# Weighted sums of gathered expert rows as four 64x64 matmuls for every slot, with a ring of seven rows in place of ten

## The chip, the cores and the metric

One core of one Trainium2 chip runs the kernel. The metric is device time in microseconds; the time before is 4205.59 us, the median of three runs (4201.82 to 4214.69).

## The reference, cut to what matters

The program is one step of a streaming encoder: projections and three kinds of attention for 1024 prompt tokens and 8 x 16 sample tokens, then a layer of product-key experts. The change touches the expert layer alone:

```python
def peer_block(xb, w_q, pk_keys, u_tab, v_tab):
    ...
    best, flat = lax.top_k(cand, PEER_TOPK)
    ...
    idx = e1 * PEER_NKEYS + e2
    g = jax.nn.softmax(best, axis=-1)
    a = jax.nn.gelu(jnp.einsum('thkd,td->thk', u_tab[idx], xb))
    return jnp.einsum('thk,thkd->td', (g * a).astype(xb.dtype), v_tab[idx])
```

Each of the 1152 tokens picks 8 heads x 16 = 128 experts. Of each it reads a row u (1024 floats) for a dot product with the token and a row v (1024 floats) that goes into a weighted sum; x1, the token's stream before the layer, is added at the end. All is float32.

## The kernel before, in words

**Tiles and slots.** `project` and `attend` fill the first 1050 us. `experts` (L1081) takes nine tiles of 128 tokens (`NT`), one token to a partition. A tile has 128 slots; slot j is one expert of each of the 128 tokens. The host lays u and v side by side, so one indirect DMA fetches 128 rows of 8 KB, 1 MB, into one place of `ring`, which has `RING` = 10 places.

**The path of a slot.** GpSimd issues the gather of slot j into place j % 10 (L1322). VectorE multiplies the u half with the token's row, which lies in PSUM, and sums it into `hid` (L1717). Slots go on in pairs (`BATCH` = 2). ScalarE applies the gelu (L1524), scales by the softmax weight (L1531) and writes a diagonal matrix of the 128 weights into one of four places of `diag` (L1540). TensorE multiplies that diagonal with the v half, in two matmuls of 128x512, into two banks of PSUM, `acc` (L1443), and counts `pe_done`. GpSimd waits for that count and issues the gather of slot j + 10 into the same place (L1344).

**The side path.** In the second half of the first five tiles, four or three of eight slots (`SIDES`, `SIDE_AT`, `sided`) take another way: ScalarE scales the v half in the ring (L1545), and GpSimd adds it to `side` (L1333), a buffer that holds x1 of the tile, loaded from a scratch in DRAM by SP (`load_rows`, L1279). These are 240 of the 1152 slots; 912 go to TensorE. `finish` (L1681) adds `acc` to `side`, and SP stores it as the output (L1300, L1310). For the last group of tiles x1 isn't in the scratch; `finish` takes it from `o_x1`, where the front left it.

**The front.** Beside the slots, the next tiles are prepared in groups, (0, 1), (2, 3, 4) and (5, 6, 7, 8) (`Front`, L976): gates (L1366), output products (L1376, L1391), norm and transposes (L1401), queries (L1414), scores (L1428), with their weights streamed from DRAM in blocks of 768 KB or 1 MB by SP (L1221). `PACES` (L1048) says how many steps of the front each engine takes after each pair of slots; the order is fixed on every queue. The last group's front ends before tile 5 begins. VectorE's part of the front ranks scores (`top`, L1565 to L1602), three pieces a head; for tiles that don't start a group the pieces follow every other pair (`RANKED`). So on every engine the work of slots and of the front alternates in one queue.

```python
for j in range(ALL):
    if sided(j):
        add(j)
    if j + RING < ALL:
        if sided(j):
            pool.wait_ge(side_done, by_side(j))
        else:
            pool.wait_ge(pe_done, by_pe(j))
        gather(j + RING)
```

Of the kernel before, what the change touches and what calls it, by code (L numbers as in the profile page):

```python
# [43 lines left out]
RING = 10  # L44
# [4 lines left out]
SIDES = (4, 4, 3, 3, 3, 0, 0, 0, 0)  # L49
PLAIN = SLOTS // 2  # L50
SIDE_AT = {0: (), 3: (1, 3, 6), 4: (1, 3, 5, 7)}


def host_constants():

    i = np.arange(P)
    k, q = i[:, None], i[None, :]
    ident = np.eye(P)
    tri = -(k >= q).astype(float)
    negones = -np.ones((P, P))  # L60
# [12 lines left out]
    iota = np.tile(np.arange(TOPK), (P, 1))  # L73
    small = np.concatenate([ident, tri, negones, mask_p, mask_s, iota], axis=1).astype(np.float32)
    wide = np.concatenate([bias(dist, ok_p), bias(dist_s, ok_s)], axis=1).astype(np.float32)
    return small, wide


CW = 5 * P + TOPK
# [983 lines left out]
def sided(j):
    return j >= PLAIN and j % 8 in SIDE_AT[SIDES[j // SLOTS]]


ALL = NT * SLOTS
SIDE_UPTO = [0]
for _j in range(ALL):
    SIDE_UPTO.append(SIDE_UPTO[-1] + sided(_j))  # L1070


def by_side(j):
    return SIDE_UPTO[j + 1]


def by_pe(j):
    return j + 1 - SIDE_UPTO[j + 1]


def experts(nc, A, S, hT_d, o_d):  # L1081

    ident, ps = S["const"][:, 0:P], S["ps"]
    iota = S["const"][:, 5 * P:5 * P + TOPK]
    NMAX = max(len(x) for x in GROUPS)
# [3 lines left out]
    with ExitStack() as ctx:  # L1089
# [3 lines left out]
        diag = sb("diag", [P, 4, P])  # L1093
# [42 lines left out]
        side_done = sem("side_done")  # L1136
# [4 lines left out]
        scaled = sem("scaled")  # L1141
# [70 lines left out]
        def _(sp):  # L1212
# [10 lines left out]
            def front(f):  # L1223
                g, n = f.g, f.n
                for tau in range(f.steps):
# [53 lines left out]
            def load_rows(m):  # L1279
                f = FRONTS[GROUP_OF[m]]  # L1280
                if f.by_scratch(m - f.base):
                    sp.wait_ge(xn_out[f.g], 16 * f.n_scratch)
                    sp.wait_ge(x_taken, m)
                    sp.dma_start(xrow[:, :], xn_d[m]).then_inc(x_in, 16)
                if f.final:
                    return
                sp.wait_ge(x1_out[f.g], 16 * f.n)
                if m >= 2:
                    sp.wait_ge(y_out[m % 2], 16 * (m // 2))
                sp.dma_start(side[:, m % 2], x1_d[m]).then_inc(side_in[m % 2], 16)  # L1290
# [4 lines left out]
            for m in range(NT):  # L1295
                for q in range(NB):
                    advance(1 + m * NB + q)
                    if q == 3 and m:
                        sp.wait_ge(y_ready, m)
                        sp.dma_start(YS[m - 1], side[:, (m - 1) % 2]).then_inc(y_out[(m - 1) % 2], 16)  # L1300
# [8 lines left out]
            sp.wait_ge(y_ready, NT)  # L1309
            sp.dma_start(YS[ST], side[:, ST % 2]).then_inc(y_out[ST % 2], 16)  # L1310
            sp.wait_ge(y_out[0], 16 * 5)
            sp.wait_ge(y_out[1], 16 * 4)

        @block.gpsimd
        def _(pool):
# [10 lines left out]
            def add(j):  # L1326
                m = j // SLOTS
                n = by_side(j)
                pool.wait_ge(scaled, n)
                if n > 1:  # L1330
                    pool.wait_ge(side_done, n - 1)
                pool.wait_ge(side_in[m % 2], 16 * (m // 2 + 1))
                nc.gpsimd.tensor_tensor(side[:, m % 2], side[:, m % 2], ring[:, j % RING, DM:2 * DM], ALU.add).then_inc(side_done, 1)  # L1333

            for j in range(RING):
                gather(j)
            for j in range(ALL):
                if sided(j):
                    add(j)
                if j + RING < ALL:  # L1340
                    if sided(j):
                        pool.wait_ge(side_done, by_side(j))
                    else:
                        pool.wait_ge(pe_done, by_pe(j))  # L1344
                    gather(j + RING)

        @block.tensor
        def _(pe):
# [86 lines left out]
            def accumulate(m, q):  # L1435
# [21 lines left out]
        def _(act):  # L1457
# [62 lines left out]
            for m in range(NT):  # L1520
                for q in range(NB):
# [12 lines left out]
                    for j in range(m * SLOTS + q * BATCH, m * SLOTS + (q + 1) * BATCH):  # L1534
                        if sided(j):
                            continue
                        d = by_pe(j) - 1
                        if d >= 4:
                            act.wait_ge(pe_done, d - 3)
                        last = nc.scalar.activation(diag[:, d % 4, :], ident, ACT.Copy, scale=wgt[:, j % SLOTS:j % SLOTS + 1])  # L1540
                    last.then_inc(diags, 1)
                    for j in range(m * SLOTS + q * BATCH, m * SLOTS + (q + 1) * BATCH):
                        if sided(j):
                            v = ring[:, j % RING, DM:2 * DM]
                            nc.scalar.activation(v, v, ACT.Copy, scale=wgt[:, j % SLOTS:j % SLOTS + 1]).then_inc(scaled, 1)  # L1545
# [10 lines left out]
        def _(dve):  # L1556
# [124 lines left out]
            def finish(m):  # L1681
                last = m * SLOTS + SLOTS - 1
# [3 lines left out]
                f = FRONTS[GROUP_OF[m]]  # L1686
                if f.final:
                    dve.wait_ge(y_out[m % 2], 16 * (m // 2))
                    x1 = x1_of(f, m - f.base)
                else:  # L1690
                    dve.wait_ge(side_in[m % 2], 16 * (m // 2 + 1))
                    x1 = side[:, m % 2]
                nc.vector.tensor_tensor(side[:, m % 2], acc.rearrange("p a n -> p (a n)"), x1, ALU.add).then_inc(y_ready, 1)
# [130 lines left out]
```

## Time and profile before

| | |
|---|---|
| median of the runs | 4205.59 us (4201.82 to 4214.69) |
| span of the profiled execution | 4212.5 us |
| TensorE busy | 3563.6 us, 85% |
| VectorE busy | 2570.1 us, 61% |
| GpSimd busy | 1673.5 us, 40% |
| ScalarE busy | 1487.6 us, 35% |
| moved by DMA | 1394.51 MB, 1208.03 MB of it by the gathers |

The profiled execution's span, from its first to its last instruction, is its own time as far as the profile shows it; it lies 6.9 us above the median, within the range of the runs. PE is TensorE, DVE VectorE, ACT ScalarE, POOL GpSimd, SP SyncE. A float32 matmul stands in the trace as two records, each with its weight load. A row of a group gives count, busy time and mean of one in ns, then the idle time ahead of it and what ended that. Matmuls overlap, so the mean of one is longer than busy time over count.

### The profile page before, as it was taken

Reading aid. Unit: us, or ns where it says so; the run is one execution under the profiler, and the core shown is the slowest. Engines: PE = TensorE matmul, PEld = TensorE weight load, DVE = VectorE, ACT = ScalarE, POOL = GpSimd, SP = SyncE. Lnnn points to the kernel's source line nnn. Section 1 sums busy time; section 2 is a strip of 40 time slices with the busy share of each in tenths; the row PEclk is TensorE's granted clock in tenths of the full one; section 3 lists DMA queues with packets and bytes.
Section 4 is the critical chain, followed back from the end, with each engine's and each line's share of the span. In section 5 each row is a group of like instructions: output and inputs, shape, how many; then the busy total and the mean of one; then the engine's idle time right before and its main releaser. Section 6 shows DMA issues by size and latency. Waiting matters only on the chain.

```text
span 4212.5 us, 35633 instructions
## 1 busy us (share of the span) xinstructions
PE 3563.6 (85%) x11097; PEld 1824.6 (43%) x11097; DVE 2570.1 (61%) x5586; ACT 1487.6 (35%) x3959; POOL 1673.5 (40%) x1407
## 2 busy tenths in 40 slices
PE   8999999899889988768988878986777777787777
PEld 4545665588545454323333344442333332333222
DVE  2131456612868866958777875786775776776444
ACT  2111457611334435343443335443232233223222
POOL 0000000000337667576766667666333333333332
PEclk9999889999999999879999989998989999999999
DMA  4302320044999999899999999999999999999998
GB/s 139 113 20 71 117 71 21 21 155 151 418 418 415 419 412 420 320 421 421 421 420 420 414 416 414 421 405 418 421 421 421 417 416 415 417 413 418 421 422 348
DMA packets 238014, 1394.51 MB, mean 331 GB/s; under 512 B 25840, under 2 KB 53744, under 8 KB 84976
## 3 DMA queue, kind: packets, MB, share of 16 engines
q0 software_dynamic: 165888, 1208.03, 69.5%
q1 hardware_dynamic: 71936, 184.21, 12.0%
q8 instruction: 87, 1.43, 0.1%
q14 instruction: 103, 0.84, 0.1%
HBM read 1364.36 MB, written 28.70 MB: 331 GB/s over the span
## 4 chain that ended last, share of the span: by engine, by line
DMA 24%; PE 17%; POOL 16%; DVE 11%; issue 9%; ACT 2%; POOLq 0%; SPq 0%; DVEq 0%; ACTq 0%
DMA ring<-in_experts_dram,idx 24%; PE ps L1443 9%; POOL side L1333 9%; POOL ring L1322 7%; DVE ring L1717 4%; PE ps L1414 3%; PE ps L1366 2%; PE ps L1391 1%; PE ps L1376 1%; ACT diag L1540 1%; DVE hot L1598 1%; DVE cand L1583 1%; DVE hot L1594 1%; DVE idx L1602 1%; ACT wgt L1531 1%
## 5 line engine op out<-in xcount | busy, mean ns | idle before, releaser
L1443 PE MATMUL ps<-ring,diag 128*128 128x512 f32 x3648 | 1816.9, 643 | 568.9 <-ACT diag L1540 555.8
L1322 POOL DMA_INDIRECT ring<-in_experts_dram,idx x1152 | 1100.7, 955 | 2043.1 <-PE ps L1443 1285.4
L1717 DVE CUSTOM_DVE_ANT_0 ring<-ring,ps 128x1024 f32<-128x1024 f32 x1152 | 1382.8, 1219 | 766.8 <-DMA ring<-in_experts_dram,idx 751.1
L1443 PEld LDWEIGHTS ps<-ring,diag 128*128 128x128 f32 x3648 | 714.5, 203 | 1582.9 <-ACT diag L1540 809.3
L1524 ACT ACTIVATE act_<-hid 128x2 f32<-128x2 f32 x576 | 117.1, 203 | 1803.4 <-DVE hid L1717 1801.8
L1333 POOL TENSOR_TENSOR side<-side,ring 128x1024 f32<-128x1024 f32 x240 | 566.9, 2362 | 55.5 <-ACT ring L1545 50.8
L1366 PE MATMUL ps<-shared 128*128 128x256 f32 (+2 forms) x1152 | 401.0, 495 | 4.5 <-PEq L536 4.5
L1540 ACT ACTIVATE diag<-const,wgt 128x128 f32<-128x128 f32 x912 | 329.8, 396 | 19.4 <-PE ps L1443 0.5
L1366 PEld LDWEIGHTS ps<-shared 128*128 128x128 f32 x1152 | 225.1, 196 | 172.6 <-issue 117.4
L316 PE MATMUL ps<-shared,hT 128*128 128x512 f32 (+1 forms) x720 | 285.4, 552 | 1.8 <-DVE mhT L430 1.3
L1531 ACT ACTIVATE wgt<-act_,gw 128x1 f32<-128x1 f32 x1152 | 276.7, 287 | 20.6 <-ACT act_ L1524 0.4
L1545 ACT ACTIVATE ring<-ring,wgt 128x1024 f32<-128x1024 f32 x240 | 271.9, 1133 | 0.0
L1414 PE MATMUL ps<-shared 128*128 128x256 f32 (+2 forms) x768 | 261.5, 488 | 1.2 <-ACT shared L1486 1.2
L1376 PE MATMUL ps<-o_x,shared 128*128 128x256 f32 (+2 forms) x576 | 204.1, 491 | 0.1
L1414 PEld LDWEIGHTS ps<-shared 128*128 128x128 f32 x768 | 146.5, 191 | 115.8 <-issue 83.3
L316 PEld LDWEIGHTS ps<-shared,hT 128*128 128x128 f32 x720 | 134.6, 191 | 131.6 <-issue 125.3
L906 DVE SCALAR_TENSOR_TENSOR sps<-ps,za 128x512 f32<-128x512 f32 x76 | 52.3, 688 | 205.9 <-ACT za L872 205.9
L668 POOL MEMSET shared<- 128x4096 f32 x1 | 3.5, 3516 | 411.9 <-POOLq L88 411.9
L1376 PEld LDWEIGHTS ps<-o_x,shared 128*128 128x128 f32 x576 | 110.9, 193 | 84.7 <-issue 60.1
L1391 PE MATMUL ps<-shared,mixn 128*128 128x256 f32 x576 | 129.9, 382 | 1.6 <-DVE mixn L1648 1.6
L441 DVE TENSOR_REDUCE nrm<-shared 128x4 f32<-128x512 f32 (+2 forms) x29 | 16.3, 562 | 179.7 <-ACT shared L367 179.7
L683 PE MATMUL ps<-sps,const 128*128 128x512 f32 x152 | 96.7, 721 | 32.5 <-DVE sps L912 17.9
(181 smaller groups left out, 2854.8 us busy)
## 6 DMA issues: line engine op xcount, KB each, us to landing
shared<-in_w_gate_o_dram SPq DMA_DIRECT2D x72, 768.0 KB
shared<-in_w_q_dram SPq DMA_DIRECT2D x24, 1024.0 KB
ring<-in_experts_dram,idx POOLq DMA_INDIRECT x1152
shared<-in_w_out_dram SPq DMA_DIRECT2D x12, 1024.0 KB
shared<-in_w_in_dram SPq DMA_DIRECT2D x5, 2048.0 KB, 8.1
o_x<-o_scratch SPq DMA_DIRECT2D x9, 768.0 KB
hT_scratch<-hT SPq DMA_DIRECT2D x9, 512.0 KB, 6.6
shared<-hT_scratch SPq DMA_DIRECT2D x9, 512.0 KB
```

The lines of the kernel that those rows point to most:

```text
L316: last = nc.tensor.matmul(ps[:, bank(u), 0:n], src[:, k, t * P:(t + 1) * P], w[:, c % 2, k, 0:n], start=(k == 0), stop=(k == KC - 1))
L1322: i = nc.gpsimd.indirect_dma_start(out=ring[:, j % RING, :], out_offset=None, in_=A["experts"], in_offset=bass.IndirectOffsetOnAxis(ap=idx ...
L1333: nc.gpsimd.tensor_tensor(side[:, m % 2], side[:, m % 2], ring[:, j % RING, DM:2 * DM], ALU.add).then_inc(side_done, 1)
L1366: last = nc.tensor.matmul(ps[:, 4 + u % 2, 0:N].rearrange("p (i t) -> p i t", t=P), w[:, k * P:(k + 1) * P], hx[:, 0:n, k, :], start=(k == ...
L1376: last = nc.tensor.matmul(ps[:, 6 + u % 2, 0:N].rearrange("p (i t) -> p i t", t=P), w[:, k * P:(k + 1) * P], o[:, 0:n, b, k - KC, :], star ...
L1391: last = nc.tensor.matmul(ps[:, 4 + x % 4, 0:2 * P], mixn[:, k * N + i * P:k * N + (i + 1) * P], w[:, k * 2 * P:(k + 1) * 2 * P], start=(k ...
L1414: last = nc.tensor.matmul(ps[:, 4 + x % 2, 0:N].rearrange("p (i t) -> p i t", t=P), w[:, c:c + P], hx[:, 0:n, k, :], start=(k == 0), stop= ...
L1443: last = nc.tensor.matmul(acc[:, h, :], diag[:, (by_pe(j) - 1) % 4, :], ring[:, j % RING, DM + h * HB:DM + (h + 1) * HB], start=(j % SLOTS ...
L1531: last = nc.scalar.activation(wgt[:, i:i + 1], act_[:, i:i + 1], ACT.Copy, scale=gw[:, m % 2, i:i + 1])
L1540: last = nc.scalar.activation(diag[:, d % 4, :], ident, ACT.Copy, scale=wgt[:, j % SLOTS:j % SLOTS + 1])
L1545: nc.scalar.activation(v, v, ACT.Copy, scale=wgt[:, j % SLOTS:j % SLOTS + 1]).then_inc(scaled, 1)
L1717: last = nc.vector.tensor_tensor_reduce(out=u, in0=u, in1=xp, scale=1.0, scalar=0.0, op0=ALU.mult, op1=ALU.add, accum_out=hid[:, j % SLOTS ...
```

## The change

All 1152 slots go to TensorE. A slot's diagonal is cut to the two 64x64 blocks that hold its weights: `diag` is 64 columns wide, built from `ident2`, two unit matrices of 64 one above the other. A slot takes four matmuls of 64x64 by 512: row half r and column half h of the v row, with output to partitions half r in bank 0 and to the other half (r ^ h) in bank 1, so that the four take the four quarters of the array. The second half of the columns therefore lies with its token halves exchanged; x1 is loaded and the output stored in three DMAs each that undo it. The side path with its semaphores goes, `side` stays as x1's and the output's buffer, x1 of the last group goes through the scratch as well, and `RING` is 7.

```diff
-RING = 10
+RING = 7
-SIDES = (4, 4, 3, 3, 3, 0, 0, 0, 0)
-PLAIN = SLOTS // 2
-SIDE_AT = {0: (), 3: (1, 3, 6), 4: (1, 3, 5, 7)}
+HALF = P // 2
...
+    ident2 = np.concatenate([np.eye(HALF)] * 2)
...
-CW = 5 * P + TOPK
+CW = 5 * P + TOPK + HALF
...
+ROWS = (slice(0, HALF), slice(HALF, P))
...
-        diag = sb("diag", [P, 4, P])
+        diag = sb("diag", [P, 4, HALF])
...
-                        if not f.final:
-                            sp.wait_ge(resid, f.outs0 + 3 * n + i + 1)
-                            sp.dma_start(x1_d[f.base + i], x1_of(f, i)).then_inc(x1_out[g], 16)
+                        sp.wait_ge(resid, f.outs0 + 3 * n + i + 1)
+                        sp.dma_start(x1_d[f.base + i], x1_of(f, i)).then_inc(x1_out[g], 16)
...
-                if f.final:
-                    return
                 sp.wait_ge(x1_out[f.g], 16 * f.n)
                 if m >= 2:
-                    sp.wait_ge(y_out[m % 2], 16 * (m // 2))
-                sp.dma_start(side[:, m % 2], x1_d[m]).then_inc(side_in[m % 2], 16)
+                    sp.wait_ge(y_out[m % 2], 48 * (m // 2))
+                sp.dma_start(side[:, m % 2, 0:HB], x1_d[m, :, 0:HB]).then_inc(side_in[m % 2], 16)
+                for r in range(2):
+                    sp.dma_start(side[ROWS[1 - r], m % 2, HB:DM], x1_d[m, ROWS[r], HB:DM]).then_inc(side_in[m % 2], 16)
+
+            def store_rows(m):
+                sp.wait_ge(y_ready, m + 1)
+                sp.dma_start(YS[m][:, 0:HB], side[:, m % 2, 0:HB]).then_inc(y_out[m % 2], 16)
+                for r in range(2):
+                    sp.dma_start(YS[m][ROWS[r], HB:DM], side[ROWS[1 - r], m % 2, HB:DM]).then_inc(y_out[m % 2], 16)
...
-            for j in range(ALL):
-                if sided(j):
-                    add(j)
-                if j + RING < ALL:
-                    if sided(j):
-                        pool.wait_ge(side_done, by_side(j))
-                    else:
-                        pool.wait_ge(pe_done, by_pe(j))
-                    gather(j + RING)
+            for j in range(RING, ALL):
+                pool.wait_ge(pe_done, j - RING + 1)
+                gather(j)
...
-                    if sided(j):
-                        continue
                     for h in range(2):
-                        last = nc.tensor.matmul(acc[:, h, :], diag[:, (by_pe(j) - 1) % 4, :], ring[:, j % RING, DM + h * HB:DM + (h + 1) * HB],
-                                                start=(j % SLOTS == 0), stop=(by_pe(j) == by_pe(m * SLOTS + SLOTS - 1)), skip_group_check=True)
+                        for r in range(2):
+                            last = nc.tensor.matmul(acc[ROWS[r ^ h], h, :], diag[ROWS[r], j % 4, :], ring[ROWS[r], j % RING, DM + h * HB:DM + (h + 1) * HB],
+                                                    start=(j % SLOTS == 0), stop=(j % SLOTS == SLOTS - 1), skip_group_check=True)
                     last.then_inc(pe_done, 1)
...
-                        last = nc.scalar.activation(diag[:, d % 4, :], ident, ACT.Copy, scale=wgt[:, j % SLOTS:j % SLOTS + 1])
+                        if j >= 4:
+                            act.wait_ge(pe_done, j - 3)
+                        last = nc.scalar.activation(diag[:, j % 4, :], ident2, ACT.Copy, scale=wgt[:, j % SLOTS:j % SLOTS + 1])
                     last.then_inc(diags, 1)
-                    for j in range(m * SLOTS + q * BATCH, m * SLOTS + (q + 1) * BATCH):
-                        if sided(j):
-                            v = ring[:, j % RING, DM:2 * DM]
-                            nc.scalar.activation(v, v, ACT.Copy, scale=wgt[:, j % SLOTS:j % SLOTS + 1]).then_inc(scaled, 1)
...
-                dve.wait_ge(pe_done, by_pe(last))
-                if by_side(last):
-                    dve.wait_ge(side_done, by_side(last))
...
+                dve.wait_ge(pe_done, (m + 1) * SLOTS)
+                dve.wait_ge(side_in[m % 2], 48 * (m // 2 + 1))
+                nc.vector.tensor_tensor(side[:, m % 2], acc.rearrange("p a n -> p (a n)"), side[:, m % 2], ALU.add).then_inc(y_ready, 1)
```

## Rows read from the trace of the kernel before

**Rows 1.** The page, the span in 40 equal slices: DMA share in tenths, and rate.
```profile
DMA  4302320044999999899999999999999999999998
GB/s 139 113 20 71 117 71 21 21 155 151 418 418 415 419 412 420 320 421 421 421 420 420 414 416 414 421 405 418 421 421 421 417 416 415 417 413 418 421 422 348
```

**Rows 2.** Windows: busy us and counts of PE, PEld, DVE, ACT, POOL; then PEclk, DMA share, GB/s.
```profile
1050.00:1700.00 650.00, 587.47 (x1745) 327.95 (x1744) 488.55 (x1119) 265.60 (x639) 379.38 (x290) 0.96 1.01 417
1700.00:1800.00 100.00, 69.00 (x190) 35.62 (x189) 90.87 (x215) 34.22 (x84) 55.67 (x39) 0.81 0.84 314
1800.00:4190.00 2390.00, 1917.81 (x4268) 821.34 (x4267) 1624.39 (x3541) 824.23 (x2408) 1232.47 (x1063) 0.93 1.01 418
4190.00:4212.00 22.00, 14.46 (x32) 5.45 (x30) 7.97 (x13) 4.13 (x15) 0.00 (x0) 0.99 0.20 81
```

**Rows 3.** Timeline of the ninth tile, one pair of slots (start, us, engine, line).
```profile
3904.14 1.22 DVE L1717 CUSTOM_DVE_ANT_0 ring<-ring,ps 128x1024 f32<-128x1024 f32 x1 [1.26 <-DMA ring<-in_experts_dram,idx]
...
3906.62 1.22 DVE L1717 CUSTOM_DVE_ANT_0 ring<-ring,ps 128x1024 f32<-128x1024 f32 x1 [1.25 <-DMA ring<-in_experts_dram,idx]
...
3909.38 3.70 PE L1443 MATMUL ps<-ring,diag 128*128 128x512 f32 x8 [1.26 <-ACT diag L1540]
...
3911.63 0.94 POOL L1322 DMA_INDIRECT ring<-in_experts_dram,idx  x1 [2.31 <-PE ps L1443]
...
3913.35 0.94 POOL L1322 DMA_INDIRECT ring<-in_experts_dram,idx  x1 [0.78 <-PE ps L1443]
```

**Rows 4.** Timeline of the first gather and its dot product.
```profile
1050.77 1.12 POOL L1322 DMA_INDIRECT ring<-in_experts_dram,idx  x1 [632.31 <-DVEq L1618]
...
1057.99 1.22 DVE L1717 CUSTOM_DVE_ANT_0 ring<-ring,ps 128x1024 f32<-128x1024 f32 x1 [6.19 <-DMA ring<-in_experts_dram,idx]
```

**Rows 5.** Groups by form, PE, 400 to 1050 us.
```profile
L816 PE MATMUL ps<-qsbT,ksbT 64*128 64x128 f32 x592 | 48.4, 309 | 0.8 <-PEq L88 0.8
...
L745 PE MATMUL ps<-wts,vsb 128*64 128x128 f32 x592 | 42.8, 289 | 0.1
...
L770 PE MATMUL ps<-PTs,mv 128*128 128x128 f32 x128 | 19.9, 319 | 0.7 <-ACT PTs L857 0.7
```

**Rows 6.** A window of the first five tiles, and the group of the weighted sums in it.
```profile
1050.00:2900.00 1850.00, 1596.88 (x4170) 793.34 (x4169) 1370.31 (x3025) 754.73 (x1837) 1179.54 (x881) 0.93 1.00 411
...
L1443 PE MATMUL ps<-ring,diag 128*128 128x512 f32 x1587 | 825.3, 657 | 252.5 <-ACT diag L1540 242.9 <-DVE side L1693 9.2 <-issue 0.3
```

**Rows 7.** Timeline, an operation of VectorE and an add of GpSimd, tile 1.
```profile
1445.38 3.42 DVE L1594 TENSOR_TENSOR hot<-partf,const 128x512 f32<-128x512 f32 x1
...
1445.88 2.36 POOL L1333 TENSOR_TENSOR side<-side,ring 128x1024 f32<-128x1024 f32 x1
```

**Rows 8.** Groups of VectorE, first in 1640 to 1834 us, then in 2900 to 4190 us.
```profile
L1591 DVE TENSOR_SCALAR part<-flat 128x16 uint32<-128x16 uint32 x8 | 12.9, 1610 | 0.3
L1583 DVE TENSOR_TENSOR cand<-v 128x256 f32<-128x256 f32 x8 | 11.3, 1417 | 0.4
...
L1594 DVE TENSOR_TENSOR hot<-partf,const 128x512 f32<-128x512 f32 x24 | 16.6, 692 | 0.8
...
L1583 DVE TENSOR_TENSOR cand<-v 128x256 f32<-128x256 f32 x24 | 10.1, 420 | 0.0
...
L1591 DVE TENSOR_SCALAR part<-flat 128x16 uint32<-128x16 uint32 x24 | 4.2, 174 | 0.8
```

**Rows 9.** The window 1140 to 1180 us.
```profile
1140.00:1180.00 40.00, 37.33 (x111) 20.07 (x110) 37.69 (x118) 18.32 (x52) 14.55 (x16) 0.96 1.01 419
```

**Rows 10.** Waits of VectorE, 1550 to 1600 us (us in total, times, longest).
```profile
DVE o_x L1656 <- PE ps L1391: 15.9, 6, 4.7
```

**Rows 11.** Timeline, the last pair of slots and the output behind it.
```profile
4204.54 3.70 PE L1443 MATMUL ps<-ring,diag 128*128 128x512 f32 x8 [1.26 <-ACT diag L1540]
...
4209.53 0.33 SPq L1310 DMA_DIRECT2D out_y_sample<-side  x1
```

More of the change, by code:

```diff
@@ L73, in host_constants @@
     iota = np.tile(np.arange(TOPK), (P, 1))
-    small = np.concatenate([ident, tri, negones, mask_p, mask_s, iota], axis=1).astype(np.float32)
+    ident2 = np.concatenate([np.eye(HALF)] * 2)
+    small = np.concatenate([ident, tri, negones, mask_p, mask_s, iota, ident2], axis=1).astype(np.float32)
     wide = np.concatenate([bias(dist, ok_p), bias(dist_s, ok_s)], axis=1).astype(np.float32)
     return small, wide
-CW = 5 * P + TOPK
+CW = 5 * P + TOPK + HALF
 WQ = 2 * PH * P
@@ L1056 @@
     PARTS_OF += [(_m, 0, PH)] if _m in FIRST_OF else [(_m, 0, 4), (_m, 4, PH)]
+ALL = NT * SLOTS
 def nth_part(m, a, b):
     return PARTS_OF.index((m, a, b)) + 1
[L1063 to L1078, printed above, removed]
+ROWS = (slice(0, HALF), slice(HALF, P))
 def experts(nc, A, S, hT_d, o_d):
@@ L1084, in experts @@
     iota = S["const"][:, 5 * P:5 * P + TOPK]
+    ident2 = S["const"][:, 5 * P + TOPK:5 * P + TOPK + HALF]
     NMAX = max(len(x) for x in GROUPS)
@@ L1135, in experts @@
         pe_done = sem("pe_done")
-        side_done = sem("side_done")
         dots = sem("dots")
@@ L1140, in experts @@
         diags = sem("diags")
-        scaled = sem("scaled")
         x_in = sem("x_in")
@@ L1298, in _ @@
                     if q == 3 and m:
-                        sp.wait_ge(y_ready, m)
-                        sp.dma_start(YS[m - 1], side[:, (m - 1) % 2]).then_inc(y_out[(m - 1) % 2], 16)
+                        store_rows(m - 1)
                     if m * NB + q in FAR_LOAD:
@@ L1308, in _ @@
                         load_rows(m + 1)
[L1309 to L1312, printed above, removed]
+            store_rows(ST)
+            sp.wait_ge(y_out[0], 48 * 5)
+            sp.wait_ge(y_out[1], 48 * 4)
         @block.gpsimd
@@ L1324, in gather @@
                 i.then_inc(ring_in[j % RING], 16)
[L1326 to L1333, printed above, removed]
             for j in range(RING):
                 gather(j)
-            for j in range(ALL):
-                if sided(j):
-                    add(j)
-                if j + RING < ALL:
-                    if sided(j):
-                        pool.wait_ge(side_done, by_side(j))
-                    else:
-                        pool.wait_ge(pe_done, by_pe(j))
-                    gather(j + RING)
+            for j in range(RING, ALL):
+                pool.wait_ge(pe_done, j - RING + 1)
+                gather(j)
         @block.tensor
@@ L1534, in _ @@
                     for j in range(m * SLOTS + q * BATCH, m * SLOTS + (q + 1) * BATCH):
-                        if sided(j):
[L1536 to L1539, printed above, removed]
-                        last = nc.scalar.activation(diag[:, d % 4, :], ident, ACT.Copy, scale=wgt[:, j % SLOTS:j % SLOTS + 1])
+                        if j >= 4:
+                            act.wait_ge(pe_done, j - 3)
+                        last = nc.scalar.activation(diag[:, j % 4, :], ident2, ACT.Copy, scale=wgt[:, j % SLOTS:j % SLOTS + 1])
                     last.then_inc(diags, 1)
-                    for j in range(m * SLOTS + q * BATCH, m * SLOTS + (q + 1) * BATCH):
-                        if sided(j):
-                            v = ring[:, j % RING, DM:2 * DM]
-                            nc.scalar.activation(v, v, ACT.Copy, scale=wgt[:, j % SLOTS:j % SLOTS + 1]).then_inc(scaled, 1)
                     advance(1 + m * NB + q)
@@ L1681, in finish @@
             def finish(m):
-                last = m * SLOTS + SLOTS - 1
-                dve.wait_ge(pe_done, by_pe(last))
-                if by_side(last):
-                    dve.wait_ge(side_done, by_side(last))
[L1686 to L1693, printed above, removed]
+                dve.wait_ge(pe_done, (m + 1) * SLOTS)
+                dve.wait_ge(side_in[m % 2], 48 * (m // 2 + 1))
+                nc.vector.tensor_tensor(side[:, m % 2], acc.rearrange("p a n -> p (a n)"), side[:, m % 2], ALU.add).then_inc(y_ready, 1)
             advance = walk(front)
```

## The prediction

> **What bounds the kernel now.** I read the time slices of the page first. From the eleventh slice on, the DMA row stands at 9 in nearly every slice and the transfer rate at 413 to 422 GB/s, one slice at 320 apart [rows 1]. The windows say it in numbers: 1050 to 1700 us at a DMA share of 1.01 and 417 GB/s, 1800 to 4190 us at 1.01 and 418 GB/s; only 1700 to 1800 (0.84) and the last 22 us (0.20) are below [rows 2]. So from 1050 us to the end this is a stream of 1152 gathers of 1 MB each with the weight loads between them. TensorE is busy 1918 of 2390 us in the long window, but it isn't what ends it.
>
> The timeline of an undisturbed stretch shows how much room the stream has [rows 3]. Two slots land at 3904.14 and 3906.62 (each dot product of VectorE waits for its DMA), the pair's diagonals and matmuls follow, TensorE works 3.70 us from 3909.38, and GpSimd reissues the two ring places at 3911.63 and 3913.35. A place is held 7.5 and 6.7 us of the 2.48 us per slot, about 3 slots; with ten places 7 gathers are under way, with seven it will be 4. A gather into an idle queue took 7.2 us, from 1050.77 to the dot product at 1057.99, with other loads beside it [rows 4]; 7 x 2.48 - 7.2 = 10.2 us is thus the hold that seven places surely bear in this stretch. Where weights share the queue (640 slots in the 1850 us of 1050 to 2900, 2.9 us each) it is 7 x 2.9 - 7.2 = 13 us.
>
> **The change, part by part.**
> *Quarters.* A slot was two matmuls, each of two records, 128x512; a pair of slots took 3.70 us [rows 3], 1.85 us a slot. Now it is four matmuls of 64x64, eight records, each streaming 512 columns. Bounds: if all four quarters run at once, half the old time, 0.93 us; if none overlap, twice, 3.7 us. What the trace has of smaller arrays: 128-column matmuls on half the rows cost 48.4/592 = 82 ns each and on half the columns 42.8/592 = 72 ns, against 19.9/128 = 155 ns on the full array [rows 5]. Both kinds of halves overlap two by two. I take that the product holds and 0.93 us a slot.
> The half-row matmuls of rows 5 go to different banks of PSUM, while here both row halves write one bank, in different partitions; no row decides that. The Trainium skill ("TensorEngine Tiling (Array Packing)", Gotcha 1) says that different row tiles cannot access the same PSUM bank simultaneously. By that rule the halves of a bank would run one after the other, and the sum would be the 4400 of the second rival.
> TensorE is not the bound, so the saving only shortens the hold: by 0.9 us for the first slot of a pair and 1.85 us for the second.
>
> *No adds on GpSimd.* 240 slots of the first five tiles go from ScalarE's scaling and GpSimd's add to TensorE. At 0.93 us that is 223 us of work; TensorE is idle 1850 - 1597 = 253 us of that stage now, and its 1587 records (397 slots) of 825 us fall to half, 413 us less [rows 6]. It fits easily. The larger effect is on VectorE. A 512-element operation that takes 692 ns undisturbed lasted 3.42 us where a GpSimd add of 2.36 us ran [rows 7]; the two don't run side by side. In 1640 to 1834 us the eight shifts of L1591 cost 1610 ns against 174, the eight additions of L1583 1417 against 420 [rows 8]: 11.5 + 8.0 = 19.5 us on two lines. That is the stall of 1700 to 1800: VectorE busy 90.9 of 100 us, DMA lost 0.16 x 100 = 16 us. Without the adds VectorE's lag falls by more than the whole stall. Worth -16 us; bounds -16 and 0.
>
> *x1 of the last four tiles through DRAM.* Before, the last group's x1 stayed on the chip; now SP stores four tiles of 512 KB and loads them again. The stream has no gap to hide them: 8 x 0.524 MB / 418 GB/s = +10 us. The side loads and output stores go in three DMAs with rows of 2 KB in place of one with 4 KB. The trace shows no such size; I take +1 us, bounds 0 and 5. SP's three issues instead of one, 0.33 us each, are behind work SP isn't late with. The last group's front ends before tile 5 begins, so its x1 is stored by the 55th pair of tile 4, where the first load is issued; nothing waits.
>
> *Seven places.* In the last four tiles (2900 us on) the hold stays under 10.2 us except where VectorE's ranking (up to 6 us in a piece) falls between; the faster matmuls take off about what such a piece adds. I take 2 us for all of them, bounds 0 and 30. In the first five tiles VectorE lags at times by whole slots, and places were what covered it. Each lag deeper than the ring costs 3 places x 2.45 = 7.4 us more than with ten. I see three: 1140 to 1180 us (VectorE 37.7 of 40 us busy, no adds there, so nothing relieves it) [rows 9], 1550 to 1600 us (VectorE waits 15.9 us for TensorE's output projection, which gets shorter) [rows 10], and 1700 to 1800 (relieved by 20 us). I count 5, 3 and 0 us, and 2 us for the rest: 10 us, bounds 0 and 60. The first stretch is then what is late next, by VectorE.
>
> *The end.* The last pair's matmuls from 4204.54 take 3.70 us [rows 11]; -1.9, and +0.7 for two more issues: -1 us.
>
> *Other edits* (half-width diagonals on ScalarE, 64 more constant columns, finish without a branch) lie beside the stream: ScalarE is busy 34 of 100 us even in the worst window [rows 2]. If this cover were gone the first wouldn't cost but save.
>
> Sum on the profiled execution: 4212.5 - 16 + 10 + 1 + 2 + 10 - 1 = 4218.5. The runs shown have a median of 4205.6, 6.9 us below the profiled span; the difference of +6 gives 4211.6, and I say **4212**. A measurement of this kernel can tell about 0.3% (12.6 us) from no change.
>
> **The rivals.**
> *Ring too short (slower).* Place: tiles 0 to 4, where weight loads and the front's matmuls stand between dot product and release. It decides if holds pass 13 us. For it: TensorE is 86% busy in this stage [rows 6] and each front step delays the release. Against: TensorE loses 413 - 223 = 190 us of work and VectorE its stretched operations. Price: a hold 2 us too long costs 2/7 = 0.29 us a slot; over a sixth to a half of the 640 slots 31 to 93 us, on the 4200 that the forecast has without its 12 us for the ring: 4230 to 4293, 4260 the likeliest. Chance 0.23.
> *Quarters of one bank don't overlap (slower; the change then doesn't do what it says).* At two at a time a slot stays at 1.85 us and 240 more slots come in: 240 x 1.85 = 444 us against 253 us idle [rows 6], at least +190: 4400. With no overlap, 1152 x 3.7 us and the 1597 - 825 = 772 us of other TensorE work lie behind 1050: over 6000. For it: the bank, and that no 64x64 matmul is in the trace; against: rows 5. Chance 0.10. The page named above has the time of this one.
> *The ring costs nothing and the rate rises (faster).* With no lag -16 + 11 - 1 = -6; it needs the 422 GB/s of the best slice throughout [rows 1], 1% of 3140 us = 30 us less: 4170 at the far end, 4188 the likelier. Against: the last tiles run at 413 to 422 without any add. Chance 0.07.
> *Forecast:* 0.60, by itself 4196 to 4232. It splits at 4218: 0.50 of it within 0.3%, 0.10 above.
>
> **The numbers.** Faster 0.07, same 0.50, slower 0.10 + 0.23 + 0.10 = 0.43. The range leaves out the overlap failure (0.10) and the far ends of the others: 4195 to 4275.
>
> **What would show it.** Right: L1443 with 9216 records on 64x64; a pair's matmuls in about 1.9 us; L1591 at 174 ns in every tile; DMA share 1.0 in 1700 to 1800; VectorE waiting for DMA in the last tiles with GpSimd's reissue 6 us after landing; in the first tiles a few windows at 0.9 or so near 1140 to 1180. Wrong: a pair of slots at 3.7 us at the full clock (bank rival); DMA share below 0.98 throughout 1050 to 2900, or below 1.0 after 2900, with VectorE waiting for DMA (ring rival); 421 GB/s or more everywhere (fast rival). A lower granted clock on TensorE, which now idles more, would give back the shorter hold in the last tiles, 0.9 to 1.85 us, and no more, as 7.5 us is still under 10.2.

## The result: 0.49% slower, and the profile after

The changed kernel takes 4229.21 us (median of five runs, 4226.76 to 4230.27) against 4211.56 of the kernel before (five runs, 4201.82 to 4216.38): a ratio of 1.0049, 95% interval 1.0037 to 1.0061. The forecast was 4212, the range 4195 to 4275. The profiled execution spans 4228.0 us.

The slices of the page of the changed kernel, busy tenths and rates as in [rows 1]:

```profile
PE   8999999899779998778888887985555555555555
...
PEclk9999889999879998889999998997778777777777
DMA  4302320044999999999999999999999999999998
GB/s 138 113 20 72 116 71 21 21 155 156 416 419 419 410 398 400 391 421 410 415 415 416 412 416 420 420 399 413 414 416 414 416 417 415 416 413 415 421 421 369
```

The place at 320 GB/s is now at 391, so most of the stall is gone. But its neighbours, 398 to 410, were 412 to 420, and the last tiles lie a little lower too. TensorE falls to 5 tenths in the last tiles and its granted clock to 7. The windows, with the columns of [rows 2]:

```profile
1050.00:1700.00 650.00, 570.07 (x2861) 273.84 (x2860) 443.30 (x1123) 200.84 (x638) 204.82 (x214) 0.92 1.01 409
1700.00:1800.00 100.00, 77.49 (x408) 34.10 (x406) 79.42 (x228) 28.77 (x99) 29.84 (x32) 0.88 0.99 389
1800.00:4190.00 2390.00, 1617.16 (x8444) 503.71 (x8444) 1555.70 (x3521) 653.02 (x2380) 851.16 (x900) 0.83 1.01 415
1050.00:2900.00 1850.00, 1553.24 (x7651) 638.96 (x7649) 1246.69 (x3026) 543.05 (x1828) 605.92 (x639) 0.91 1.01 411
1140.00:1180.00 40.00, 24.95 (x144) 10.07 (x136) 33.25 (x99) 16.11 (x47) 13.21 (x14) 0.81 1.01 414
```

The DMA share is 1.01 in most windows, as before, and yet the rate is 409 in place of 417 and 415 in place of 418: the queue looks full on average while it moves less. In 1700 to 1800 us 389 GB/s stand against 314 [rows 2]. In 1140 to 1180 us, where I expected the next lag, VectorE is busy 33.3 us in place of 37.7 [rows 9] and the rate is 414 in place of 419.

Two pairs of slots in the ninth tile, to be held against [rows 3] (timeline):

```profile
3914.56 1.22 DVE L1674 CUSTOM_DVE_ANT_0 ring<-ring,ps 128x1024 f32<-128x1024 f32 x1 [1.63 <-DMA ring<-in_experts_dram,idx]
...
3917.05 1.22 DVE L1674 CUSTOM_DVE_ANT_0 ring<-ring,ps 128x1024 f32<-128x1024 f32 x1 [1.26 <-DMA ring<-in_experts_dram,idx]
...
3919.54 1.22 DVE L1674 CUSTOM_DVE_ANT_0 ring<-ring,ps 128x1024 f32<-128x1024 f32 x1 [1.26 <-DMA ring<-in_experts_dram,idx]
3919.70 3.32 PE L1416 MATMUL ps<-ring,diag 64*64 64x512 f32 x16 [2.93 <-ACT diag L1510]
...
3921.99 0.94 POOL L1311 DMA_INDIRECT ring<-in_experts_dram,idx  x1 [4.00 <-PE ps L1416]
3922.01 1.22 DVE L1674 CUSTOM_DVE_ANT_0 ring<-ring,ps 128x1024 f32<-128x1024 f32 x1 [1.24 <-DMA ring<-in_experts_dram,idx]
...
3923.33 0.94 POOL L1311 DMA_INDIRECT ring<-in_experts_dram,idx  x1 [0.40 <-PE ps L1416]
...
3924.66 1.95 PE L1416 MATMUL ps<-ring,diag 64*64 64x512 f32 x16 [1.65 <-ACT diag L1510]
...
3926.06 0.94 POOL L1311 DMA_INDIRECT ring<-in_experts_dram,idx  x1 [1.79 <-PE ps L1416]
...
3927.30 0.94 POOL L1311 DMA_INDIRECT ring<-in_experts_dram,idx  x1 [0.30 <-issue]
```

The pair that landed at 3919.54 and 3922.01 is multiplied in 1.95 us from 3924.66 and its places are reissued at 3926.06 and 3927.30: holds of 6.5 and 5.3 us in place of 7.5 and 6.7. A hold is the time from the start of a slot's dot product to the issue that reuses its place. The granted clock in these 1.95 us was 1.00. The pair before it, landed at 3914.56 and 3917.05, took 3.32 us at a granted clock of 0.58, and its places were reissued at 3921.99 and 3923.33: holds of 7.4 and 6.3 us, nearly those of the kernel before. Over all slots of the last four tiles the mean hold fell from 7.7 to 6.4 us, over the first five from 10.5 to 7.7. The two groups of the page:

```profile
L1416 PE MATMUL ps<-ring,diag 64*64 64x512 f32 x9216 | 1439.3, 754 | 889.2 <-ACT diag L1510 879.5
...
L1311 POOL DMA_INDIRECT ring<-in_experts_dram,idx x1152 | 1092.4, 948 | 2694.3 <-PE ps L1416 1927.6
```

9216 records of 64x64 are there, eight a slot. VectorE's short operations in 1640 to 1834 us are at the undisturbed time of [rows 8]:

```profile
L1549 DVE TENSOR_TENSOR cand<-v 128x256 f32<-128x256 f32 x8 | 3.4, 422 | 0.4
...
L1557 DVE TENSOR_SCALAR part<-flat 128x16 uint32<-128x16 uint32 x8 | 1.4, 177 | 0.3
```

177 and 422 ns in place of 1610 and 1417. What holds this stretch now is in the next two views, windows first, then the groups of TensorE in 1650 to 1750 us:

```profile
1550.00:1600.00 50.00, 43.05 (x239) 25.18 (x238) 24.73 (x47) 20.43 (x50) 15.60 (x16) 0.88 0.97 369
1650.00:1750.00 100.00, 100.00 (x507) 50.53 (x509) 85.78 (x253) 28.59 (x104) 28.56 (x30) 1.00 0.99 389
2900.00:4170.00 1270.00, 700.78 (x3992) 170.06 (x3996) 821.90 (x1830) 334.50 (x1268) 472.40 (x499) 0.77 1.01 416
```

```profile
L1388 PE MATMUL ps<-shared 128*128 128x384 f32 x187 | 64.8, 494 | 0.0
L1416 PE MATMUL ps<-ring,diag 64*64 64x512 f32 x248 | 30.3, 602 | 0.0
```

TensorE is busy 100 of 100 us from 1650 to 1750. Query matmuls of the front take 64.8 us of it, the quarters 30.3. The chain of work that ended last shows who held the rest up (1500 to 1850 us: start, us, what):

```profile
1666.50 1.88 PE ps L1416 x16
1668.38 2.78 PE ps L1388 x8
...
1714.15 1.35 PE ps L1402 x12
...
1748.29 1.22 DVE ring L1674
1749.51 1.13 DVE ring L1674
```

From 1614 to 1715 us it runs on TensorE without a break, quarters (L1416) in turn with query and score matmuls (L1388, L1402); from about 1718 to 1762 it runs mostly on VectorE, dot products and ranking. So the first part of the stall now belongs to TensorE, and VectorE still holds up what follows: it is busy 85.8 us in 1650 to 1750, against 88.7 before. In 1550 to 1600 us VectorE waits for TensorE's output projection, as in [rows 10]:

```profile
DVE o_x L1622 <- PE ps L1365: 17.3, 6, 5.1
```

### The profile page after: what moved, and what is told of

Same layout as the page of the kernel before. It is cut to its first block, busy times and chain, and to the rows that moved or that the text cites. A ratio compares the mean times of both kernels' runs of the same rounds, so it can differ in the third digit from the quotient of the medians.

```text
span 4228.0 us, 46334 instructions
## 1 busy us (share of the span) xinstructions
PE 3260.1 (77%) x16665; PEld 1449.7 (34%) x16665; DVE 2450.0 (58%) x5586; ACT 1249.1 (30%) x3959; POOL 1098.4 (26%) x1167
## 4 chain that ended last, share of the span: by engine, by line
DMA 32%; PE 27%; DVE 13%; issue 4%; ACT 4%; POOL 1%; SPq 0%; DVEq 0%; ACTq 0%; POOLq 0%
DMA ring<-in_experts_dram,idx 31%; PE ps L1416 12%; DVE ring L1674 6%; PE ps L1340 6%; PE ps L1388 4%; PE ps L1350 3%; PE ps L1365 2%; ACT diag L1510 2%; ACT wgt L1504 1%; DVE hot L1564 1%; DVE hot L1560 1%; DVE idx L1568 1%; POOL ring L1311 1%; ACT act_ L1497 1%; DVE flat L1556 1%
## 5 line engine op out<-in xcount | busy, mean ns | idle before, releaser
L1416 PE MATMUL ps<-ring,diag 64*64 64x512 f32 x9216 | 1439.3, 754 | 889.2 <-ACT diag L1510 879.5
L1416 PEld LDWEIGHTS ps<-ring,diag 64*64 64x64 f32 x9216 | 355.9, 159 | 1881.2 <-ACT diag L1510 1317.2
L1340 PE MATMUL ps<-shared 128*128 128x256 f32 (+2 forms) x1152 | 414.3, 507 | 5.0 <-PEq L535 4.5
L1510 ACT ACTIVATE diag<-const,wgt 128x64 f32<-128x64 f32 x1152 | 338.0, 340 | 18.8
L1340 PEld LDWEIGHTS ps<-shared 128*128 128x128 f32 x1152 | 217.5, 196 | 211.6 <-issue 155.6
L1388 PE MATMUL ps<-shared 128*128 128x256 f32 (+2 forms) x768 | 270.3, 500 | 1.2 <-ACT shared L1459 1.2
L1388 PEld LDWEIGHTS ps<-shared 128*128 128x128 f32 x768 | 142.0, 193 | 141.6 <-issue 107.8
L1365 PEld LDWEIGHTS ps<-shared,mixn 128*128 128x128 f32 x576 | 108.4, 192 | 36.9 <-issue 23.0
L1674 DVE DVE_READ_ACCUMULATOR2_ANT hid<- 128x1 f32 x1152 | 95.0, 82 | 0.0
```

Of the source, the lines that this page charges most:

```text
L1340: last = nc.tensor.matmul(ps[:, 4 + u % 2, 0:N].rearrange("p (i t) -> p i t", t=P), w[:, k * P:(k + 1) * P], hx[:, 0:n, k, :], start=(k == ...
L1365: last = nc.tensor.matmul(ps[:, 4 + x % 4, 0:2 * P], mixn[:, k * N + i * P:k * N + (i + 1) * P], w[:, k * 2 * P:(k + 1) * 2 * P], start=(k ...
L1388: last = nc.tensor.matmul(ps[:, 4 + x % 2, 0:N].rearrange("p (i t) -> p i t", t=P), w[:, c:c + P], hx[:, 0:n, k, :], start=(k == 0), stop= ...
L1416: last = nc.tensor.matmul(acc[ROWS[r ^ h], h, :], diag[ROWS[r], j % 4, :], ring[ROWS[r], j % RING, DM + h * HB:DM + (h + 1) * HB], start=( ...
L1510: last = nc.scalar.activation(diag[:, j % 4, :], ident2, ACT.Copy, scale=wgt[:, j % SLOTS:j % SLOTS + 1])
L1674: last = nc.vector.tensor_tensor_reduce(out=u, in0=u, in1=xp, scale=1.0, scalar=0.0, op0=ALU.mult, op1=ALU.add, accum_out=hid[:, j % SLOTS ...
```

## The experiments

The time ahead of the first dot product differs between executions by up to 19 us (1041.28 to 1059.92 in the thirteen profiles), whatever the change. So beside each ratio, which comes from all runs and is to the kernel before on the same chip, I give the time from the first dot product to the end of the profile, which is one execution. In the kernel before it is 4212.5 - 1057.99 = 3154.5 us [rows 4], in the changed one 4228.0 - 1059.67 = 3168.3, by this row of its timeline:

```profile
1059.67 1.22 DVE L1674 CUSTOM_DVE_ANT_0 ring<-ring,ps 128x1024 f32<-128x1024 f32 x1 [6.13 <-DMA ring<-in_experts_dram,idx]
```

| kernel | ratio to before (95%) | first dot product to end |
|---|---|---|
| before | 1 | 3154.5 |
| changed | 1.0049 (1.0037 to 1.0061) | 3168.3 |
| e8_change_again | 1.0041 (1.0026 to 1.0056) | 3170.6 |
| e1_quarters_ring10 | 1.0004 (0.9991 to 1.0017) | 3152.0 |
| e7_quarters_ring8 | 1.0020 (1.0009 to 1.0031) | 3157.8 |
| e2_before_ring7 | 1.0349 (1.0324 to 1.0374) | 3286.9 |
| e3_before_no_sides | 1.0331 (1.0311 to 1.0350) | 3286.9 |
| e4_no_exchange | 1.0024 (1.0013 to 1.0036) | 3159.7 |
| e9_split_not_exchanged | 1.0056 (1.0042 to 1.0070) | 3166.5 |
| e11_no_exchange_ring10 | 0.9981 (0.9971 to 0.9991) | 3143.2 |
| e12_before_x1_scratch | 1.0017 (1.0007 to 1.0027) | 3159.5 |
| e5_exchange_on_dve_ring7 | 0.9991 (0.9979 to 1.0003) | 3148.0 |
| e6_exchange_on_dve_ring10 | 0.9960 (0.9947 to 0.9973) | 3134.9 |

The profiles also tell in which tile the time lies. A tile is taken here from the start of its first dot product to that of the next tile, the ninth to its last dot product. The first row is in us, the others are differences to it:

| kernel | 1 | 2 | 3 | 4 | 5 | 6 | 7 | 8 | 9 |
|---|---|---|---|---|---|---|---|---|---|
| before | 381.1 | 411.0 | 352.0 | 361.5 | 345.1 | 323.2 | 326.3 | 324.9 | 318.6 |
| changed | -2.3 | -3.1 | +1.3 | +4.6 | +6.5 | +2.5 | +1.8 | +2.5 | -0.4 |
| e1_quarters_ring10 | -1.9 | -14.5 | -0.9 | +4.3 | +2.9 | +2.9 | +2.3 | +1.7 | 0.0 |
| e6_exchange_on_dve_ring10 | -3.1 | -15.8 | -0.3 | +1.9 | -3.0 | +0.2 | -0.2 | -0.1 | 0.0 |
| e12_before_x1_scratch | +0.5 | -5.7 | -0.6 | -0.5 | +7.8 | +1.3 | +1.2 | +1.0 | 0.0 |
| e2_before_ring7 | +26.1 | +25.5 | +18.1 | +16.2 | +10.2 | +12.3 | +14.6 | +10.2 | -0.7 |

e12_before_x1_scratch changes nothing before the last group's x1 is stored, so its -5.7 in the second tile is how far two executions can lie apart there.

**The ring alone, under the quarters.** The changed kernel with ten places:

```diff
-RING = 7
+RING = 10
```

> The changed kernel with ten places. Theory (the ring costs about 10 to 12 us, mostly where VectorE lags in the second tile; the x1 traffic and the split copies cost about 11; the stall gives back 16): 4212 to 4219 us, ratio to the kernel before 1.000 to 1.002, and the second tile (1450 to 1700 us) back at 415 GB/s or more. Rival (the ring is free, and the reads of the quarters or the many short records slow the DMA's writes): 4226 to 4230 as with seven places, and the second tile still near 402 GB/s.

It came to 1.0004: three places are worth 0.45%, 19 us by the ratios and 16 by the profiles. The rival falls: with the same quarters and the same records the rate comes back, as its windows show:

```profile
1050.00:1700.00 650.00, 568.46 (x2874) 274.15 (x2873) 446.46 (x1135) 202.63 (x643) 208.77 (x218) 0.93 1.01 417
...
1550.00:1600.00 50.00, 43.76 (x254) 26.61 (x253) 27.52 (x54) 21.73 (x56) 17.18 (x16) 0.93 0.99 399
1650.00:1750.00 100.00, 100.00 (x515) 50.23 (x507) 85.79 (x252) 28.67 (x104) 30.46 (x32) 1.00 0.99 400
2900.00:4170.00 1270.00, 699.46 (x3992) 168.99 (x3996) 820.58 (x1828) 333.49 (x1265) 469.40 (x499) 0.76 1.01 418
```

417 GB/s against 409 in 1050 to 1700 us, 399 against 369 in 1550 to 1600 us, 400 against 389 in 1650 to 1750 with TensorE just as full. By the table of tiles 11.4 us of it lie in the second tile, 2.2 in the third and 3.6 in the fifth; the last four tiles together take 1300 us with seven places as with ten.

**The ring alone, in the kernel before.** The same edit the other way (`RING = 7`):

> The kernel before with seven places and nothing else. Theory: its places are held 11 to 18 us in the first five tiles against the 13 that seven places bear, and the stall near 1750 grows: 4240 to 4300 us, and DMA share under 1 in several windows before 2900; after 2900 almost nothing. Rival (places are no limit): 4205 to 4215.

It was 1.0349, 147 us (132 by the profiles), beyond my theory's range, and not only in the first tiles:

```profile
1650.00:1750.00 100.00, 90.76 (x286) 51.08 (x284) 80.50 (x183) 35.25 (x87) 61.35 (x44) 0.95 0.95 375
1050.00:2900.00 1850.00, 1564.48 (x4056) 773.57 (x4056) 1303.33 (x2891) 718.07 (x1745) 1108.09 (x827) 0.92 0.97 391
2900.00:4170.00 1270.00, 934.68 (x1898) 374.42 (x1899) 823.18 (x1864) 366.51 (x1240) 496.52 (x501) 0.92 0.99 404
```

The last tiles run at 404 GB/s in place of 419 (below), where I had reckoned "almost nothing". The short operations that wait for GpSimd are still there:

```profile
L1591 DVE TENSOR_SCALAR part<-flat 128x16 uint32<-128x16 uint32 x8 | 15.4, 1924 | 0.3
```

So the same three places cost 147 us with the holds of the kernel before and its adds on GpSimd, and 19 us with those of the changed kernel. The mean hold in e2_before_ring7 was 9.7 us in the first five tiles, where only 40 of 640 passed 13 us, and 96 us were lost there. In tiles six to eight the mean was 8.0 us, under the 10.2 of my rule, and 37 us were lost; in the ninth, where VectorE has no ranking left, the mean was 7.1 and nothing was lost. That the ranking between the dot products makes the difference is argued, not tried. For comparison the same windows of the kernel before:

```profile
1650.00:1750.00 100.00, 89.29 (x289) 50.65 (x288) 88.66 (x210) 38.03 (x96) 58.38 (x42) 0.93 0.94 369
2900.00:4170.00 1270.00, 962.47 (x1999) 385.75 (x1998) 823.53 (x1833) 363.81 (x1273) 482.36 (x506) 0.95 1.01 419
```

**Eight places.** `RING = 8` in the changed kernel:

> The changed kernel with eight places. Theory (each place covers a lag of 2.45 us in a few stretches, so cost falls off with the first place added): 8 to 12 us of the 19 come back, 4217 to 4221, ratio 1.002 to 1.003. Rival (linear in places): 6 us come back, 4222 to 4224. Rival (pairs of slots fit an even ring): most of it, 4211 to 4214.

1.0020: 12 us of the 19 come back by the ratios, 11 by the profiles. That is in the theory's range of 8 to 12 us, and the pairing of slots plays no visible part. The linear rival (6 us) is less likely, but with 0.1% to either side of both ratios it isn't excluded.

**All slots on TensorE without the quarters.**

```diff
-SIDES = (4, 4, 3, 3, 3, 0, 0, 0, 0)
+SIDES = (0, 0, 0, 0, 0, 0, 0, 0, 0)
```

> The kernel before with all slots on TensorE as full 128x128 matmuls, ten places, no adds on GpSimd. Theory: VectorE's short operations are at 174 and 420 ns everywhere, but 240 x 1.85 = 444 us come onto TensorE in the first five tiles against 253 us idle: 4380 to 4450 us, TensorE over 95% busy there. Rival (VectorE was the limit of these tiles, not TensorE): under 4250.

1.0331, below my theory's range but far from the rival's. VectorE is relieved just as by the change, and it helps nothing, since TensorE is full, 1792 of 1850 us (groups in 1640 to 1834 us, then the window):

```profile
L1583 DVE TENSOR_TENSOR cand<-v 128x256 f32<-128x256 f32 x7 | 3.0, 423 | 0.4
...
L1591 DVE TENSOR_SCALAR part<-flat 128x16 uint32<-128x16 uint32 x7 | 1.2, 175 | 0.2
```

```profile
1050.00:2900.00 1850.00, 1791.65 (x4820) 897.52 (x4821) 1160.69 (x2827) 543.14 (x1698) 562.00 (x591) 0.99 0.97 384
```

So the quarters are what makes it possible to take the adds off GpSimd. The opposite, quarters with the side path kept, wasn't run, so what the quarters and the missing adds bring is known only together.

**The copies that exchange token halves.** The changed kernel with one copy for each x1 load and each output store:

```diff
-                sp.dma_start(side[:, m % 2, 0:HB], x1_d[m, :, 0:HB]).then_inc(side_in[m % 2], 16)
-                for r in range(2):
-                    sp.dma_start(side[ROWS[1 - r], m % 2, HB:DM], x1_d[m, ROWS[r], HB:DM]).then_inc(side_in[m % 2], 16)
+                sp.dma_start(side[:, m % 2], x1_d[m]).then_inc(side_in[m % 2], 16)
```

> The changed kernel with x1 loads and output stores in one DMA each with 4 KB rows; x1 of the last group still goes through the scratch. Left out: the exchange of token halves, so columns 512 on of x1 and of the output stay exchanged. Theory: the split copies cost 9 x 2 x (128 x 2 x 90 - 128 x 160) / 16 ns = about 3 us: 4224 to 4227. Rival (the three copies cost only their packets' few tenths of a us each): 4228 to 4230, not told apart from the changed kernel.

1.0024: the split copies cost 0.25%, 10 us, three times my figure and ten times the 1 us of the prediction. Then three copies as in the change, but each half to its own partitions (`ROWS[r]` in place of `ROWS[1 - r]`):

> The changed kernel, seven places, with the three copies for each x1 load and output store, but each half of the rows to its own partitions. Left out: the exchange, so columns 512 on of x1 are added to, and of the output stored from, the wrong token half. It tells where the 10 us of the split copies (e4_no_exchange against the changed kernel) come from. Theory A (number and size: copies of 2 KB rows take more of the DMA's time): as the changed kernel, ratio 1.004 to 1.005. Theory B (the exchange across partitions sends each engine's rows to other ports): as e4_no_exchange, ratio 1.002 to 1.003.

1.0056, not told apart from the changed kernel: it is the number or the size of the copies (which of the two, these runs don't tell), not the crossing of partitions. And single copies with ten places (e4 with `RING = 10`):

> e4_no_exchange with ten places: single copies, x1 of the last group through the scratch; left out is the exchange of the token halves. From the first dot product to the end the changed kernel took 3168 us, 3152 with ten places, 3160 with single copies, 3135 with ten places and neither scratch nor split copies. Theory (what the split copies add beyond their packets' 3 us comes from the short ring, so with ten places they cost 3 to 6): 3146 to 3149. Rival (they cost 9 to 10 with any ring): 3142 to 3143.

3143.2 us and 0.9981, against 3152.0 and 1.0004 with the split: 9 to 10 us again. The rival was right; the cost doesn't come from the short ring. The changed kernel's issues:

```profile
x_scratch<-o_x SPq DMA_DIRECT2D x9, 512.0 KB, 14.4
...
side<-x_scratch SPq DMA_DIRECT2D x9, 256.0 KB
side<-x_scratch SPq DMA_DIRECT2D x18, 128.0 KB
...
out_y_prompt<-side SPq DMA_DIRECT2D x8, 256.0 KB
out_y_prompt<-side SPq DMA_DIRECT2D x16, 128.0 KB
```

Three issues stand for one on loads and stores, 36 more in all. By my estimate the packets of these copies take 3 us more. The traces bear that out and show the rest: summed over SP's queue and divided by 16 engines, packets took 1 to 4 us longer in the profiles with split copies than in those without (e4, e11), and the packets of the gathers themselves took 6 to 7 us longer (2937.2 us in the changed kernel against 2931.2 in e4, 2924.9 in e1 against 2918.4 in e11). Why the gathers' packets are slower beside the split copies, no run here tells.

**x1 of the last group through DRAM.** In the kernel before:

```diff
-                        if not f.final:
-                            sp.wait_ge(resid, f.outs0 + 3 * n + i + 1)
-                            sp.dma_start(x1_d[f.base + i], x1_of(f, i)).then_inc(x1_out[g], 16)
+                        sp.wait_ge(resid, f.outs0 + 3 * n + i + 1)
+                        sp.dma_start(x1_d[f.base + i], x1_of(f, i)).then_inc(x1_out[g], 16)
...
-                if f.final:
-                    return
```

> The kernel before with x1 of the last four tiles stored to the scratch and loaded again, nothing else. Theory (no gap in the queue hides them): 10 us more by bytes over rate, up to 12, so 3164 to 3167 from the first dot product on against 3154.5, ratio 1.002 to 1.003. Rival (hidden): 3154 to 3157, ratio under 1.001.

1.0017 (1.0007 to 1.0027), 7 us, and 5 by the profiles: not hidden. It is under the theory's 1.002 to 1.003, but the interval, 3 to 11 us, holds the 10 us of bytes over rate, and in the tiles that it touches, five to eight, the profile is 11 us longer.

**Without either.** VectorE makes the exchange while it adds x1, from PSUM of one half of the partitions to SBUF of the other, and x1 of the last group comes from where the front left it:

```diff
+                nc.vector.tensor_tensor(side[:, m % 2, 0:HB], acc[:, 0, :], x1[:, 0:HB], ALU.add)
+                for r in range(2):
+                    last = nc.vector.tensor_tensor(side[ROWS[r], m % 2, HB:DM], acc[ROWS[1 - r], 1, :], x1[ROWS[r], HB:DM], ALU.add)
+                last.then_inc(y_ready, 1)
```

> The changed kernel, seven places, with the exchange of token halves made by VectorE where it adds the sums to x1 (three operations in place of one), single copies of 4 KB rows, and x1 of the last group taken from where the front left it. Theory (split copies about 10 us, x1 through the scratch 10 us, ring the rest): 4229 - 20 + 9 x 0.7 = 4213 to 4218, ratio 1.001 to 1.003. Rival (the x1 traffic fills gaps of the queue and is free): 4218 to 4223, ratio about 1.004.

0.9991, better than the theory and the rival had it. Against e4_no_exchange, which has single copies too, it saves 12 us by the profiles and 14 by the ratios: the traffic of the scratch, less what three adds in place of one cost. With ten places:

> The same with ten places. Theory: 19 us for the ring as in e1_quarters_ring10, so 4188 to 4196, ratio 0.996 to 0.998, faster than both kernels; DMA share 1.0 from 1050 to 4190. Rival (gains of ring and copies overlap): 4198 to 4206.

0.9960 (0.9947 to 0.9973), 4187.54 us median against 4208.32 of the kernel before in the same comparison: faster than both kernels, at the near edge of the theory's range. The ring is worth 13 us here, not the 19 of the theory, which was met because e5 was faster than thought. Without the copies the last four tiles take as long as in the kernel before, and the gain lies in the second tile, where the stall was (table of tiles). In 1550 to 1600 us it moves 410 GB/s against 369 of the changed kernel (409 in the stretch of the same slots, 10 us earlier); TensorE is still near full in 1650 to 1750; an exchanging add takes 0.69 us:

```profile
1550.00:1600.00 50.00, 37.05 (x236) 20.76 (x235) 26.48 (x48) 24.42 (x58) 16.43 (x17) 0.95 1.01 410
1650.00:1750.00 100.00, 93.17 (x492) 46.30 (x488) 88.16 (x263) 29.79 (x108) 30.46 (x32) 0.97 1.00 397
2900.00:4170.00 1270.00, 703.30 (x4016) 170.07 (x4016) 824.85 (x1838) 336.16 (x1276) 468.77 (x497) 0.76 1.01 416
```

```profile
L1657 DVE TENSOR_TENSOR side<-ps,o_x x8: 683/688/694, 3207.3 to 4180.4; 64x512 f32<-64x512 f32 x8
```

An eleventh place (e10_exchange_on_dve_ring11) doesn't fit: with it a buffer of 4096 bytes a partition finds 3360 left, so what it would bring isn't known.

**The changed kernel once more**, as a reference on the chip of three of these:

> The changed kernel itself on the chip of these runs, as a reference: ratio 1.0037 to 1.0061 to the kernel before.

1.0041 (1.0026 to 1.0056). It starts 9.6 us earlier and moves 373 GB/s in the stretch where the changed kernel moves 369, so the dip there is the kernel's and not one execution's.

## Where the forecast held and where it was off, by its own steps

The measured 4229 lies inside the range of 4195 to 4275, but 17 us above the likeliest value, and it is slower by more than 0.3%, the class I gave 0.43 against 0.50 for "same". The pieces add up: +0.45% for the ring (e1), +0.25% for the split copies (e4), +0.17% for x1 through DRAM (e12), and -0.40% for what the quarters and the missing adds bring when nothing else is paid (e6): +0.47%, against +0.49% measured. In us of about 4210: 19 + 10 + 7 - 17 = 19. The sum is no finer than its parts, each of which has 0.1% to either side: the ring and the copies are both counted from the changed kernel, and with its second measurement, 1.0041, the same sum gives +0.31% against +0.41%. Nor are the pieces independent. The ring costs 16 us by the profiles with the scratch traffic, with split copies (changed against e1) and with single ones (e4 against e11), and 13 without both (e5 against e6).

- *The bound.* Right: the DMA stream ends the kernel, and TensorE's saving counts only where it releases places sooner.
- *Quarters.* Right: all four overlap, 1.95 us a pair at a granted clock of 1.00 against the 1.86 forecast. The rule of the Trainium skill ("TensorEngine Tiling (Array Packing)", Gotcha 1), that different row tiles cannot access the same PSUM bank simultaneously, would have made it 3.7: the trace doesn't show it for row halves that write different partitions of one bank.
- *No adds on GpSimd.* Right in kind: 1610 to 177 ns and 1417 to 422 ns, and the second tile, where the stall lies, is 15 to 16 us shorter in e1 and e6 than in the kernel before (9 to 10 against e12). The -16 - 1 us of the stall and the end stand against -17 measured in e6; that they agree so closely is in part chance, as e6 also holds the shorter holds of all other tiles and the three adds. What I had not seen is that the stretch then belongs first to TensorE, 100 of 100 us, and then to VectorE again, so that with seven places 11 us of the tile are lost again. "What is late next" was this, not VectorE at 1140 us.
- *x1 through DRAM.* +10 forecast, 7 measured (3 to 11). The reason, no gap to hide in, was right.
- *The split copies.* This step failed: +1 us with bounds 0 to 5; measured 10. I priced the packets of the copies, and not what they do to the gathers beside them. That the total still lies in the range is owed to the wide bounds of the ring, not to this term.
- *Seven places.* A term mis-sized and misplaced: 12 us forecast, 19 measured (bounds 0 to 60). I put 5 us at 1140 to 1180 us, and the first tile is the same with seven places as with ten within 0.4 us; why VectorE's lag there is smaller than before isn't shown. I put 3 us at 1550 to 1600, expecting VectorE's wait of 15.9 us for the output projection [rows 10] to get shorter, and 0 at 1700 to 1800. The second tile, which holds both, lost 11 of the 16 us. The projection isn't made by quarters, and VectorE waits for it as long as before, 17.3 us. In 1614 to 1715 us TensorE is full with the front's matmuls, between which the release waits (read from the chain; no run changed the front). The rule I built, a hold of 10.2 us that seven places surely bear in the last tiles, didn't hold in e2_before_ring7: 404 in place of 419 GB/s, with the holds of the kernel before, 8.0 us on average where it lost. The changed kernel, with mean holds of 6.4 us, loses nothing there with seven places against ten. The rule leaves out that a slot that has landed can wait for VectorE before its hold begins; that this is what made it fail is argued.
- *The clock.* Right: it fell to 0.77 in the last tiles and gave back part of the shorter hold, 7.4 and 6.3 us for the slow pair above; more than that it didn't take in these tiles, where three more places bring nothing.

The ring rival, at 0.23, had the right sign and one of the two causes, but at 4260 a time too high, and its condition wasn't met: 3 of the 640 holds of the first five tiles passed 13 us. The sum of the forecast, +6 us, lacked 9 us of copies and 7 of ring; 3 came back at x1.

## What to carry to other kernels

Where a stream of transfers is the bound, a faster engine beside it is worth what it shortens the time that buffers are held, and buffers given up are paid at the stretches where any engine lags: the same three places cost 147 us with slow releases and 19 us with fast ones. A mean hold that the places should bear isn't enough: e2_before_ring7 lost 37 us with holds of 8.0 us against the 10.2 reckoned. When one engine's stall is relieved, read who is full in the same stretch before counting the whole stall as gained. A layout that makes DMA undo it should be tried with the undoing on an engine with time left; here three short adds on VectorE replaced 36 more copies and the trip through DRAM, and with ten places turned 0.49% slower into 0.40% faster.

## What the runs showed of the hardware that I had not expected

- Four 64x64 float32 matmuls by 512 columns, two of them into each bank, ran in about 0.98 us a slot, half the 1.85 us of two full-array ones.
- A DMA share of 1.01 doesn't say that the rate is full: 409 GB/s and 417 GB/s both stood at 1.01, and e2_before_ring7 moved 404 at 0.99 where 419 stood at 1.01. Here the GB/s row told more than the share.
- 54 copies of 128 and 256 KB in place of 18 of 512 KB cost 9 to 10 us in a full queue, with ten places as with seven, and 6 to 7 us of it stood in the gathers' packets.
- With TensorE busy 701 of 1270 us in the last tiles in place of 962, its granted clock was 0.77 in place of 0.95: a pair took 3.32 us at a granted clock of 0.58 beside others of 1.95 at 1.00. That pair's places came free about 1 us later. In these tiles it cost nothing that three more places could bring back: 1300 us with seven as with ten.
- VectorE added from PSUM of partitions 64 to 127 into SBUF of partitions 0 to 63, and the reverse, in 0.69 us, the same as the straight 128-partition add of 512 columns (0.69).
